# Memory keys in plain fp32, squares in four column strips, and early sample loads in a decoder step

**Profiler page.** One profiled execution on the slowest core, in us unless ns is written; L12 is line 12 of the kernel. 1 busy time (PEld: TensorE's weight loads), 2 busy tenths in 40 slices (PEclk: granted clock), 3 DMA queues, 4 the chain that ended last, 5 costly groups with the idle time before them and its releaser, 6 DMA issues. The chain is left out here.

```text
span 2071.1 us, 27820 instructions
## 1 busy us (share of the span) xinstructions
PE 1870.9 (90%) x10898; PEld 1669.9 (81%) x10898; DVE 1199.1 (58%) x1664; ACT 480.1 (23%) x803; POOL 632.1 (31%) x453
## 2 busy tenths in 40 slices
PE   6998888799998998799948989999999999999995
PEld 6998544356666997688827979999999999999984
DVE  7886599766655339523313497545445555545547
ACT  4022323244445323222203232001001100100011
POOL 3331499600000239521003543223223223223210
PEclk9999999899999999899979999999999999999997
DMA  5214322100000214200072211111111111111102
GB/s 159 96 41 79 147 92 92 62 1 1 1 1 12 94 44 155 111 31 10 0 320 80 72 62 41 52 41 41 51 41 41 51 41 41 51 41 41 51 14 86
DMA packets 42716, 128.44 MB, mean 62 GB/s; under 512 B 12464, under 2 KB 18736, under 8 KB 40016
## 3 DMA queue, kind: packets, MB, share of 16 engines
q1 hardware_dynamic: 40128, 105.72, 14.9%
q0 software_dynamic: 1792, 18.88, 2.4%
q10 hardware_dynamic: 720, 2.79, 0.4%
HBM read 118.81 MB, written 8.56 MB: 61 GB/s over the span
## 5 line engine op out<-in xcount | busy, mean ns | idle before, releaser
L252 POOL CAST w_hi<-raw 128x1024 fp32r<-128x1024 f32 x114 | 135.1, 1185 | 1165.5 <-PE ps L281 608.9
L281 PE MATMUL ps<-xo_hi,w_hi 128*128 128x384 f32 (+1 forms) x1248 | 292.9, 333 | 16.7 <-issue 5.3
L254 POOL TENSOR_TENSOR w_lo<-raw,w_hi 128x1024 fp32r<-128x1024 f32 x114 | 288.0, 2526 | 9.1
L281 PE MATMUL ps<-xo_lo,w_hi 128*128 128x384 f32 (+1 forms) x1248 | 290.5, 331 | 0.0
L281 PE MATMUL ps<-xo_hi,w_lo 128*128 128x384 f32 (+1 forms) x1248 | 290.0, 330 | 0.0
L281 PEld LDWEIGHTS ps<-xo_hi,w_hi 128*128 128x128 f32 x1248 | 218.5, 190 | 20.6 <-issue 12.0
L281 PEld LDWEIGHTS ps<-xo_lo,w_hi 128*128 128x128 f32 x1248 | 218.8, 189 | 0.2
L281 PEld LDWEIGHTS ps<-xo_hi,w_lo 128*128 128x128 f32 x1248 | 218.7, 189 | 0.0
L2520 DVE TENSOR_TENSOR xo<-ps,xo 128x768 f32<-128x768 f32 (+1 forms) x160 | 108.4, 719 | 130.6 <-PE ps L281 130.6
L377 DVE SCALAR_TENSOR_TENSOR x<-u_prompt,vecs,x 128x1024 f32<-128x1024 f32 x120 | 164.8, 1373 | 3.4
L2472 DVE TENSOR_TENSOR ffn_g_prompt<-ffn_g_prompt,ffn_rstd 128x1024 f32<-128x1024 f32 x22 | 67.3, 3061 | 169.6 <-ACT ffn_g_sample L2337 169.6
(11 more groups left out here) (339 smaller groups left out, 3304.7 us busy)
## 6 DMA issues: line engine op xcount, KB each, us to landing
raw<-in_units SPq DMA_DIRECT2D x128, 512.0 KB, 3.2
xs_keys<-in_cache_k_t SPq DMA_DIRECT2D x8, 1024.0 KB, 9.8
xs_vals<-in_cache_v_t SPq DMA_DIRECT2D x16, 512.0 KB, 12.3
x<-in_x_t SPq DMA_DIRECT2D x8, 544.0 KB, 8.9
out_y_t<-x SPq DMA_DIRECT2D x2, 1792.0 KB, 6.6
out_old<-in_x_t ACTq DMA_DIRECT2D x5, 544.0 KB, 3.6
out_old<-in_x_t SPq DMA_DIRECT2D x3, 544.0 KB, 8.0
mla_wq<-in_w_q_t SPq DMA_DIRECT2D x1, 1536.0 KB, 8.7
```

The source lines that it names most:

```text
L252: nc.gpsimd.tensor_copy(K.w_hi[:, s, :], K.raw[:, s, :]).then_inc(K.hi_done[s], 1)
L254: nc.gpsimd.tensor_tensor(K.w_lo[:, s, :], K.raw[:, s, :], K.w_hi[:, s, :].bitcast(F32), ALU.subtract).then_inc(K.split_done[s], 1)
L281: mm = nc.tensor.matmul(out(at, n), w, x(k, at, n), start=first and k == 0 and p == 0, stop=last and k == len(tiles) - 1 and p == 2)
```

**Timings so far.**

| what | before |
|---|---|
| time, median of 3 runs | 2072.8 us (2072.49 to 2075.2) |
| profiled execution, own time | 2072.92 us |
| its span | 2071.1 us |
| TensorE matmul busy | 1870.9 us (90%) |
| VectorE busy | 1199.1 us (58%) |
| GpSimd busy | 632.1 us (31%) |
| ScalarE busy | 480.1 us (23%) |
| fetch of a unit into raw, issue to landing | 3.2 us (median) |
| fetch of one sample's keys (1 MB) | 9.8 us (median) |

**Reference program.**

```python
x = x + rms_norm(m, g_post_mix)             # m: output projection of the token mixer
mm = rms_norm(mem_prompt, g_mem)            # 256 memory tokens x 1024
mem_k = mm @ w_xk; mem_v = mm @ w_xv        # both are outputs too
q = rms_norm(x, g_pre_x) @ w_xq             # 4 heads of 256
s = einsum('bshd,bnhd->bhsn', q, mem_k) * X_SCALE   # sample rows use cached keys and values
xa = einsum('bhsn,bnhd->bshd', softmax(s), mem_v)   # w_xo follows in the next stage
```

**Modification.** Key units go to TensorE as plain fp32, straight from `raw`, against the unsplit memory `mem_whole`, which is now kept whole (all 8 tiles). GpSimd splits only the value units, and passes the semaphores of the key slot on once the key unit is used. The squares of four tiles are kept, and summed in four strips of 32 output columns each, after pairs 5 and 7; a last product with ones adds the strips. The reciprocals go to the start of the prompt's cross-attention. The buffers of the residual's old tiles go from 3 to 2. The loads of the first four samples' keys and values are issued in the prompt's cross-attention when its last projection is done, into space that the halves of x held; the samples' queries are cleared and staged by group of four samples.

```diff
-        OLD = 3
+        OLD = 2
+        SIDE = 4
-        sq, post = sb("sq", [P, 2, T]), sb("post", [P, T])
+        sq, post = sb("sq", [P, SIDE, T]), sb("post", [P, T])
-        mem_sq, mem_whole = sb("mem_sq", [P, 2, N_MEM]), sb("mem_whole", [P, 2, N_MEM])
+        mem_sq, mem_whole = sq[:, 2:SIDE, 0:N_MEM], sb("mem_whole", [P, KD, N_MEM])
-        TILES_AFTER = {1: [0], 2: [1, 2], 3: [3, 4], 4: [5], 5: [6, 7]}
-        SUMS_AFTER = {2: [0], 3: [1, 2], 4: [3, 4], 5: [5], 6: [6, 7]}
+        TILES_AFTER = {1: [0], 2: [1], 3: [2], 4: [3, 4], 5: [5], 6: [6, 7]}
+        FOURS_AFTER = {5: 0, 7: 1}
...
-            split_units(nc, pool, K, OUT_PAIRS + KV_PAIRS)
...
+            def split_values(first, last):
+                with pool.Fori(first, last) as j:
+                    pool.wait_ge(K.unit_in[1], 16 * j + 16)
+                    pool.wait_ge(K.unit_used[1], j)
+                    pool.sem_inc(K.may_split, 1)
+                    nc.gpsimd.tensor_copy(K.w_hi[:, 1, :], K.raw[:, 1, :]).then_inc(K.hi_done[1], 1)
+                    pool.wait_ge(K.hi_done[1], j + 1)
+                    nc.gpsimd.tensor_tensor(K.w_lo[:, 1, :], K.raw[:, 1, :], K.w_hi[:, 1, :].bitcast(F32),
+                                            ALU.subtract).then_inc(K.split_done[1], 1)
+                    pool.wait_ge(K.unit_used[0], j + 1)
+                    pool.sem_inc(K.hi_done[0], 1)
+                    pool.sem_inc(K.split_done[0], 1)
+            split(K.fed, base + OUT_PAIRS)
+            split_values(base + OUT_PAIRS, base + OUT_PAIRS + KV_PAIRS)
+            split(base + OUT_PAIRS + KV_PAIRS, K.fed + OUT_PAIRS + KV_PAIRS)
...
             def memory_unit(u):
...
+                if s == 0:
+                    for k in range(KD):
+                        mm = nc.tensor.matmul(kv_acc(u), K.raw[:, s, k * P:(k + 1) * P], mem_whole[:, k, :],
+                                              start=k == 0, stop=k == KD - 1)
...
-            def add_squares(k):
-                pe.wait_ge(x_squared, k + 1)
+            def add_squares(four):
+                pe.wait_ge(x_squared, SIDE * four + SIDE)
                 for c, (at, n) in enumerate(THIRDS):
-                    mm = nc.tensor.matmul(K.ps[:, STAT_BANKS[c], 0:n], K.ones[:, :], sq[:, k % 2, at:at + n],
-                                          start=k == 0, stop=k == KD - 1)
-                mm.then_inc(x_total, 1)
+                    for i in range(SIDE):
+                        mm = nc.tensor.matmul(K.ps[32 * i:32 * i + 32, STAT_BANKS[c], 0:n], K.ones[:, 0:32],
+                                              sq[:, i, at:at + n], start=four == 0, stop=SIDE * four + SIDE == KD)
...
             turn_values(KV_PAIRS - 1)
+            for c, (at, n) in enumerate(THIRDS):
+                pe.wait_ge(x_side_out, c + 1)
+                nc.tensor.matmul(K.ps[:, STAT_BANKS[c], 0:n], K.ones[:, :], post[:, at:at + n], start=True, stop=True
+                                 ).then_inc(x_total, 1)
...
+            act.wait_ge(x_side, KD)
+            for c, (at, n) in enumerate(THIRDS):
+                nc.scalar.activation(post[:, at:at + n], K.ps[:, STAT_BANKS[c], 0:n], ACT.Identity
+                                     ).then_inc(x_side_out, 1)
             take_values(KV_PAIRS - 1)
...
-                nc.vector.reciprocal(rstd[:, at:at + n], rstd[:, at:at + n]).then_inc(x_rstd, 1)
...
(the prompt's cross-attention)
+            for s in range(2):
+                sp.wait_ge(used[s], base + XH)
+            for b in range(4):
+                sp.dma_start(K.xs_keys[:, b, :, :], K.A.cache_k_t[b]).then_inc(K.xs_keys_in[b], 16)
+            for v in range(8):
+                sp.dma_start(K.xs_vals[:, v, :], K.A.cache_v_t[v // 2, :, v % 2, :]).then_inc(K.xs_vals_in[v], 16)
...
+            for at, n in THIRDS:
+                nc.vector.reciprocal(rstd[:, at:at + n], rstd[:, at:at + n]).then_inc(inverted, 1)
+            dve.wait_ge(inverted, len(THIRDS))
             set_q(0)
...
(the samples' cross-attention)
-                pe.wait_ge(staged, XH)
+                pe.wait_ge(staged, XH * (g + 1))
...
-            nc.vector.memset(qd[:, :, :, :], 0.0).then_inc(cleared, 1)
+            for g in range(GROUPS):
+                nc.vector.memset(qd[:, g * SIDE:(g + 1) * SIDE, :, :], 0.0).then_inc(cleared, 1)
```

More of the change, by code:

```diff
@@ L1492, in out_stage @@
         old_in = [sem(f"old_in{r}") for r in range(OLD)]
-        scaled, added, x_squared, x_hi_made, x_lo_made, x_total, x_rooted, x_rstd = (
-            sem(x) for x in ("scaled", "added", "x_squared", "x_hi_made", "x_lo_made", "x_total", "x_rooted", "x_rstd"))
+        scaled, added, x_squared, x_hi_made, x_lo_made, x_side, x_side_out, x_total, x_rooted = (
+            sem(x) for x in ("scaled", "added", "x_squared", "x_hi_made", "x_lo_made", "x_side", "x_side_out", "x_total",
+                             "x_rooted"))
         kv_out, v_turned, v_out, stored = (sem(x) for x in ("kv_out", "v_turned", "v_out", "stored"))
@@ L1519, in _, with split @@
         def _(pool):
-            split_units(nc, pool, K, OUT_PAIRS + KV_PAIRS)
+            def split(first, last):
+                with pool.Fori(first, last) as j:
+                    for s in range(2):
+                        pool.wait_ge(K.unit_in[s], 16 * j + 16)
+                        pool.wait_ge(K.unit_used[s], j)
+                        pool.sem_inc(K.may_split, 1)
+                        nc.gpsimd.tensor_copy(K.w_hi[:, s, :], K.raw[:, s, :]).then_inc(K.hi_done[s], 1)
+                        pool.wait_ge(K.hi_done[s], j + 1)
+                        nc.gpsimd.tensor_tensor(K.w_lo[:, s, :], K.raw[:, s, :], K.w_hi[:, s, :].bitcast(F32),
+                                                ALU.subtract).then_inc(K.split_done[s], 1)
+            def split_values(first, last):
+                with pool.Fori(first, last) as j:
+                    pool.wait_ge(K.unit_in[1], 16 * j + 16)
+                    pool.wait_ge(K.unit_used[1], j)
+                    pool.sem_inc(K.may_split, 1)
+                    nc.gpsimd.tensor_copy(K.w_hi[:, 1, :], K.raw[:, 1, :]).then_inc(K.hi_done[1], 1)
[8 more added lines that the diff above has]
+            split(base + OUT_PAIRS + KV_PAIRS, K.fed + OUT_PAIRS + KV_PAIRS)
         @block.tensor
@@ L1537, in memory_unit @@
                 s, j = u % 2, OUT_PAIRS + u // 2
-                pe.wait_ge(K.split_done[s], base + j + 1)
+                if s == 0:
+                    pe.wait_ge(K.unit_in[s], 16 * (base + j + 1))
+                else:
+                    pe.wait_ge(K.split_done[s], base + j + 1)
                 if u >= 4:
                     pe.wait_ge(kv_out, u - 3)
-                accumulate(nc, K, lambda at, n: kv_acc(u)[:, at:at + n], s, lambda k, at, n: mem_hi[:, k, at:at + n],
-                           lambda k, at, n: mem_lo[:, k, at:at + n], chunks=[(0, N_MEM)]).then_inc(used[s], 1)
+                if s == 0:
+                    for k in range(KD):
+                        mm = nc.tensor.matmul(kv_acc(u), K.raw[:, s, k * P:(k + 1) * P], mem_whole[:, k, :],
+                                              start=k == 0, stop=k == KD - 1)
+                else:
+                    mm = accumulate(nc, K, lambda at, n: kv_acc(u)[:, at:at + n], s,
+                                    lambda k, at, n: mem_hi[:, k, at:at + n], lambda k, at, n: mem_lo[:, k, at:at + n],
+                                    chunks=[(0, N_MEM)])
+                mm.then_inc(used[s], 1)
             def turn_values(j):
@@ L1551, in turn_values @@
                 mm.then_inc(v_turned, 1)
-            def add_squares(k):
-                pe.wait_ge(x_squared, k + 1)
+            def add_squares(four):
+                pe.wait_ge(x_squared, SIDE * four + SIDE)
                 for c, (at, n) in enumerate(THIRDS):
-                    mm = nc.tensor.matmul(K.ps[:, STAT_BANKS[c], 0:n], K.ones[:, :], sq[:, k % 2, at:at + n],
-                                          start=k == 0, stop=k == KD - 1)
-                mm.then_inc(x_total, 1)
+                    for i in range(SIDE):
+                        mm = nc.tensor.matmul(K.ps[32 * i:32 * i + 32, STAT_BANKS[c], 0:n], K.ones[:, 0:32],
+                                              sq[:, i, at:at + n], start=four == 0, stop=SIDE * four + SIDE == KD)
+                        if c == len(THIRDS) - 1:
+                            mm.then_inc(x_side, 1)
             for u in range(2 * OUT_PAIRS):
@@ L1577, in _ @@
                 memory_unit(2 * j + 1)
-                if j == min(SUMS_AFTER):
+                if j == min(FOURS_AFTER):
                     pe.wait_ge(rooted, 3)
-                for k in SUMS_AFTER.get(j, []):
-                    add_squares(k)
+                if j in FOURS_AFTER:
+                    add_squares(FOURS_AFTER[j])
             turn_values(KV_PAIRS - 1)
+            for c, (at, n) in enumerate(THIRDS):
+                pe.wait_ge(x_side_out, c + 1)
```

(62 more changed lines are left out.)

**Outcome.** The edit saved 1.2% of the run time.

The changed kernel takes 2046.73 us (median of 4 runs, 2045.78 to 2051.2); the kernel before, run beside it, 2072.64 us. The ratio is 0.9882, with a 95% interval of 0.9862 to 0.9902: 25.9 us, or 1.2%, faster. The profiled executions have spans of 2044.7 and 2071.1 us.

What follows compares the result with a forecast made beforehand. The prediction took GpSimd's splits of keys and values to bound the output stage's memory part. About 12 us less there and 12 us less in the samples' stage, together 24 us, gave 2049 us, range 2039 to 2060 us.

Steps and rivals of the forecast that it cites:

- The 12 us for the output stage: Output stage: last value 11 us earlier, squares' tail giving back about 6 us, reciprocals of 6.98 us moved; about 12 us less.
- the squares' longer tail: End of the output stage: four strips, copies, total and root give back about 6 us.
- Samples' stage, forecast 12 us: Samples' stage: early loads shrink the first keys' wait from 13.39 to some 3 us; second keys still need their transfer; 12 us less.
- GpSimd is spared half, and the gain is not that half: Memory part: value splits wait for the previous value unit and its fetch; 9.4 us a pair against some 10.7 us.
- GpSimd's splits bound the memory part: Memory part of the output stage: splits cost GpSimd 4.82 us a unit, about 9.6 us a pair; TensorE needs 2.9 us a unit.
- The reciprocals, 6.98 us, are off the path: Output stage's end: three reciprocals, 6.98 us, move under the next stage's first projection, which takes some 24 us with the second.
- The key unit's own price: Memory part, TensorE: eight plain fp32 products of 256 columns take about 3.5 us a key unit.
- The strongest way to a slower kernel: Memory part: fetch, key unit, split, value unit in line, 14.4 us a pair, about 2080 us; chance of slower 0.03.

**Why the prediction was right, and where its terms were not.**

The main cause of the 25.9 us is twofold. The samples' stage, from the end of the prompt's cross-attention to the next stage, went from 57.07 to 44.81 us, because the first samples' keys and values are fetched under the last head: with only these loads put back to the start of the stage it took 57.14 us again, and the kernel 2059.6 us. And the end of the output stage, from the first memory product to the next stage's first product, went from 94.55 to 86.09 us. In the two traces six pairs of units give 3.6 us of that (10.33 and 9.73 us a pair), the way from the last value unit's split to the last memory product 3.7 us, as the squares no longer stand ahead of the last pair, and the tail behind that product 1.2 us; no single edit carries all of it.

**The forecast of 2049 us (range 2039 to 2060) held; the measured time is 2046.7 us.** That it came so close is in part luck. The sum had 12 us for each of the two stages. The traces show 12.3 and 8.5 us, and 4.0 us more of the difference between the two profiled executions arise ahead of the change, in code that is the same in both: 3.3 us of them near 420 to 430 us, where TensorE's granted clock was 0.59 and 0.73 in the one and 1.00 in the other.

The 12 us for the output stage were 11 us from the pairs, less 6 us for the squares' longer tail, plus 7 us for the reciprocals. In these traces each of the three was too large. The memory part gained 7.3 us, at a granted clock of 0.91; in the one execution that kept the full clock there, with the same code, it was 13.5 us shorter than before. The new tail cost 2.8 us: with the reciprocals put back, the first of them started 4.92 us after the last memory product, against 2.12 us before. Moving the reciprocals gave 4.0 us. The errors of the last two cancel.

**Samples' stage, forecast 12 us, measured 12.3 us: right.** The wait for the first keys was forecast to shrink from 13.39 to about 3 us, for clearing and staging, and is 2.99 us, ended by ScalarE's staging. The second keys still wait for their transfer (4.33 us, from 5.64 us), as was said.

**"GpSimd is spared half, and the gain is not that half": right; the size was too large.** The forecast was 9.4 us a pair against 10.7 us, as a value's split must wait for the previous value unit and its fetch. The 10.7 us were taken from the stage's ends, and so held the last pair's delay too. Over six pairs the trace before shows 10.33 us, the changed kernel 9.73 us (9.0 to 9.7 us in four executions of the same code): 0.6 us a pair. With GpSimd splitting the keys too, it was 10.16 us. A second cast of each value unit made the pairs in the middle 10.43 us and the kernel 7.8 us longer, though in the changed kernel GpSimd is busy for only 35.86 of the 77.71 us: an engine can be half idle and still stand in the chain. Two parts of this term were off and cancelled: the split takes 4.1 us on average, not 4.8 us, and the wait before it 5.6 us, not 4.6 us.

**"GpSimd's splits bound the memory part": only up to its last pair.** With the key splits put back, GpSimd ran nearly without a gap as before, and yet the memory part took 81.16 us and not 84.99 us. The timeline of TensorE before shows what held the last pair (L1556 is the sum of squares, L281 the last pair's key unit):

```profile
840.90 1.99 PE L1556 MATMUL ps<-out_sq,ones 128*128 128x384 f32 x6
...
846.71 3.17 PE L1556 MATMUL ps<-out_sq,ones 128*128 128x384 f32 x6 [3.82 <-ACT out_sq L1618]
849.21 0.88 PE L281 MATMUL ps<-out_mem_hi,w_hi 128*128 128x256 f32 x1
...
853.14 0.38 PE L1549 MATMUL ps<-ident,out_v_t 128*128 128x128 f32 x2
```

In TensorE's order the squares of the last two tiles stood ahead of the last pair, and waited for ScalarE's squares, which follow VectorE's additions of 2.84 us on average beside the splits. GpSimd had this key unit split at 843.3 us, and TensorE took it up at 849.21 us. The change puts that sum behind the last pair, which the prediction did not count as a gain; it listed the strips only as a cost at the stage's end. With the squares summed over the whole array, at the same two places, each sum took 7.47 us in place of 2.04 us and the output stage 93.76 us in place of 86.09 us, close to the 94.55 us of before; at these places a sum that costs little is needed.

**"The reciprocals, 6.98 us, are off the path": off, but worth 4.0 us.** This term was mis-sized. With them put back, the tail behind the last memory product was 12.36 us against 8.38 us. Once they are gone another thing ends the stage: SyncE waits for the store of the last values. With that wait moved into the next stage the tail was 6.08 us. The two together are 12.36 - 6.08 = 6.3 us, near the forecast 7; 2.3 us of them were covered by the store, which the prediction did not look for.

**The key unit's own price was right:** 3.5 us forecast, and 3.62 us for eight plain fp32 products of 256 columns, against 24 steps of 0.12 us. The Trainium skill's page "FP8 and Floating Point Precision", section "TensorE Precision Notes", has true fp32 as four passes through the array. The trace is near that: 3.62 us / 8 = 0.45 us a product, 3.8 times a step of 0.12 us.

**The strongest way to a slower kernel did not come about:** fetch, key unit, split and value unit in one line, 14.4 us a pair. The key's fetch and product run beside the next split, and the pair took 9.73 us.

How the 8.5 us split between the edits can be told only roughly. The changed code of the memory part took 71.46 to 77.71 us in four executions, at granted clocks from 1.00 down to 0.91. Against these, the run with the key splits put back (81.16 us, clock 0.92) is 3.5 to 9.7 us longer, and 5.2 us longer than the one at the same clock (76.01 us). The share of the key splits is therefore some microseconds, and not settled better than that. The kernel before has one trace only, and the new order of the residual's tiles was not tried alone.

**What to carry to other kernels.**

Before counting an engine's saved work as gain, follow one unit through its buffers: with one buffer per slot the pace is used, fetched, split, used again, and halving the engine's load gave 0.6 of 10.3 us a pair. Look at what stands behind the wait that is taken away, here a store that kept back 2.3 us of what the moved reciprocals could give, and at what stands in an in-order queue ahead of the last units. Loads that open a stage are worth issuing as soon as their space is free: 8 MB under the last head took a wait of 13.39 us down to 2.99 us.

**What the runs showed of the hardware.**

VectorE and GpSimd slow each other, and the one that starts later bears it. In the changed kernel's memory part GpSimd's cast takes 1.04 to 2.05 us and its subtraction 2.36 or 3.26 us. A subtraction of 2.36 us ran from 797.66 to 800.02 us; VectorE's two-input pass that started at 797.92 us took 3.24 us in place of 1.34 us, and ended 1.14 us after the subtraction. Where VectorE's pass ran first, until 789.71 us, the subtraction that started at 788.65 us took 3.26 us. The records read as if the two took turns. The rows of the first case, from the timelines of the two engines:

```profile
797.66 2.36 POOL L1545 TENSOR_TENSOR w_lo<-raw,w_hi 128x1024 fp32r<-128x1024 f32 x1
...
797.92 3.24 DVE L1718 SCALAR_TENSOR_TENSOR hx_lo<-x,vecs,hx_hi 128x1088 fp32r<-128x1088 f32 x1 [4.87 <-ACT hx_hi L1663]
```

Before, with both busy nearly all the time, most casts took 2.10 us and most subtractions 3.3 us, and VectorE's two-input addition took 2.84 us on average, against 1.29 us where nothing held it up. The Trainium skill's "GPSIMD Engine Reference", section "1. Specifications", says that GpSimd shares its SBUF interfaces with VectorE and contends with VectorE instructions of two SBUF inputs; the trace agrees, and gives the price: 1.4 to 2.2 times the duration by these figures.

Behind some of its waits TensorE also worked at a lower clock. In the changed kernel it waited 3.24 us for a split up to 791.97 us. It then did the first half of the value unit in steps of 0.12 us at the full clock (2.4 GHz), and from about 793.6 us the second half in steps of 0.21 us, at a granted clock of 0.50, which is the lower level (1.2 GHz):

```profile
791.97:793.20 1.23, 1.23 (x10) 1.23 (x11) 1.09 (x1) 0.00 (x0) 0.00 (x0) 1.00 0.00 0
793.60:796.10 2.50, 2.50 (x14) 2.50 (x13) 0.00 (x0) 0.00 (x0) 0.00 (x0) 0.50 0.47 187
```

As the value unit stands in the chain, this lengthens the pair. In the execution that kept the full clock through the memory part, with the same code there, the six pairs took 54.0 us, 9.0 us each, against 9.73 us. What makes the clock fall is not settled: in that execution TensorE waited 3.16 us ahead of the last value unit, and did the unit at the full clock. Whether the kernel before, with GpSimd as its pace there, would lose as much to such drops was not tried.
